# Output projections as plain fp32 matmuls in place of three fp32r products

## What was changed

The fp32 matmul reads the attention output in `hT` and the strip in the ring directly, one matmul for each chunk in place of three. `split_wo` and `split_out` are gone, with their semaphore counts and the buffers `o_high` and `wo_high`. The first tile waits for the strip's load, and each half of a tile for ScalarE's copy. The splits of the QKV projections stay.

```diff
--- before.py
+++ after.py
@@ -135,17 +135,13 @@
             def part(name, shape):
                 return shared.enter_context(nc.sbuf_tensor(name, shape, F32R))
 
-            part("over_val", [P, TILES // 2, D])
-            o_high = part("o_high", [P, 2, KC, P])
+            part("over_val", [P, TILES, D])
             x_low = part("x_low", [P, KC, TILES * P])
             part("over_tokm", [P, TILES // 2, D])
             w_high = [part("w_high_2", [P, KC // 2, STRIP])]
             w_low = part("w_low", [P, 3, KC, STRIP])
             x_high = part("x_high", [P, KC, TILES * P])
             w_high = [part(f"w_high_{i}", [P, KC // 2, STRIP]) for i in range(2)] + w_high
-            part("over_cst", [P, CONST_COLS])
-            part("over_resid", [P, TILES, D])
-            wo_high = part("wo_high", [P, 2, KC, STRIP])
 
 
         with nc.sbuf_tensor("expert_sets", [P, 2, 3, KC * STRIP], F32) as expert_sets:
@@ -407,37 +403,8 @@
             qkv_pos.append([(gs.index(g), sum(gg == g for gg, _ in qkv_jobs[l][:n]), g not in
                              [gg for gg, _ in qkv_jobs[l][n + 1:]]) for n, (g, _) in enumerate(qkv_jobs[l])])
 
-        HALF_STRIPS = 2 * (6 + 2)
-        HALF_INPUTS = [4 + 2 * len(t) for t in TILES_OF]
-
-        def split_wo(eng, l, j):
-
-            st = at[l]["wo", j]
-            for half in range(2):
-                ks = slice(half * KC // 2, (half + 1) * KC // 2)
-                if eng is nc.scalar:
-                    wait_strip(eng, l, st)
-                    eng.wait_ge(s_sc[l], len(units[l]))
-                    eng.copy(wo_high[:, j, ks], strip(l, st)[:, ks]).then_inc(s_whi, 1)
-                else:
-                    eng.wait_ge(s_whi, HALF_STRIPS * l + 12 + 2 * j + half + 1)
-                    eng.tensor_tensor(w_low[:, strips[l][st][4], ks], strip(l, st)[:, ks], wo_high[:, j, ks],
-                                      ALU.subtract).then_inc(s_wlo, 1)
-
-        def split_out(eng, l, m):
-
-            t = TILES_OF[l][m]
-            for half in range(2):
-                ks, cols = slice(half * KC // 2, (half + 1) * KC // 2), slice(t * P, (t + 1) * P)
-                if eng is nc.scalar:
-                    eng.wait_ge(s_oc[l], 2 * m + half + 1)
-                    if m >= 2:
-                        eng.wait_ge(s_wm[l], 2 * (m - 1))
-                    eng.copy(o_high[:, m % 2, ks], hT[:, ks, cols]).then_inc(s_xhi, 1)
-                else:
-                    eng.wait_ge(s_xhi, sum(HALF_INPUTS[:l]) + 4 + 2 * m + half + 1)
-                    eng.tensor_tensor(x_low[:, ks, cols], hT[:, ks, cols], o_high[:, m % 2, ks],
-                                      ALU.subtract).then_inc(s_xlo, 1)
+        HALF_STRIPS = 2 * 6
+        HALF_INPUTS = [4, 4]
 
         def split_weights(eng, l, p, half):
 
@@ -977,14 +944,10 @@
                     act.copy(hT[:, 0:4, t * P:(t + 1) * P],
                              ps[:, 2].rearrange("p (k t) -> p k t", t=P)).then_inc(s_h2A[l], 1)
 
-                split_wo(act, l, 0)
                 turned_out(0)
-                split_out(act, l, 0)
-                split_wo(act, l, 1)
                 for m in range(NT[l]):
                     if m + 1 < NT[l]:
                         turned_out(m + 1)
-                        split_out(act, l, m + 1)
                     if m >= 1:
                         norm2(m - 1)
                         turned_h(m - 1)
@@ -1246,13 +1209,8 @@
                         scale_out(u)
 
 
-                split_wo(dve, l, 0)
-                split_out(dve, l, 0)
                 if l == 0:
-                    normalise_heads(1)
-                split_wo(dve, l, 1)
-                if l == 0:
-                    for m in range(2, TILES):
+                    for m in range(1, TILES):
                         normalise_heads(m)
 
 
@@ -1285,8 +1243,6 @@
                                     ps[:, 3].rearrange("p (k t) -> p k t", t=P)).then_inc(s_h2D[l], 1)
 
                 for m in range(NT[l]):
-                    if m + 1 < NT[l]:
-                        split_out(dve, l, m + 1)
                     add_out(m, 0)
                     add_out(m, 1)
                     norm2(m)
@@ -1665,17 +1621,13 @@
                         j = 2 * m + hf
                         if j >= 2:
                             pe.wait_ge(s_we[l], j - 1)
+                        if m == 0:
+                            wait_strip(pe, l, at[l]["wo", hf])
                         for k in range(KC):
-                            half = k // (KC // 2)
-                            if k % (KC // 2) == 0:
-                                pe.wait_ge(s_xlo, sum(HALF_INPUTS[:l]) + 4 + 2 * m + half + 1)
-                                pe.wait_ge(s_wlo, HALF_STRIPS * l + 12 + 2 * hf + half + 1)
-                            o_low = x_low[:, k, t * P:(t + 1) * P]
-                            high, low = wo_high[:, hf, k], w_low[:, strips[l][at[l]["wo", hf]][4], k, :]
-                            for i, (o_part, w_part) in enumerate(((o_high[:, m % 2, k], high), (o_high[:, m % 2, k], low),
-                                                                  (o_low, high))):
-                                mm = pe.matmul(ps[:, j % 2], o_part, w_part, start=(k == 0 and i == 0),
-                                               stop=(k == KC - 1 and i == 2))
+                            if hf == 0 and k % (KC // 2) == 0:
+                                pe.wait_ge(s_oc[l], 2 * m + k // (KC // 2) + 1)
+                            mm = pe.matmul(ps[:, j % 2], hT[:, k, t * P:(t + 1) * P], strip(l, at[l]["wo", hf])[:, k, :],
+                                           start=(k == 0), stop=(k == KC - 1))
                         mm.then_inc(s_wm[l], 1)
 
                 def logits(m):
```

## The program it belongs to

```python
def diff_attention(h_lat, h_ctx, w_qkv, w_o, ..., lambda_init, cos, sin, ctx_out):   # layer 0
    ...
    def finish(o):
        o = rms_norm(o, subln_g) * (1.0 - lambda_init)
        b, _, n, _ = o.shape
        return o.transpose(0, 2, 1, 3).reshape(b, n, D_MODEL) @ w_o
    y_lat = finish(...)
    y_ctx = finish(...) if ctx_out else None
    return y_lat, y_ctx

def neighborhood_attention(h_lat, h_ctx, w_qkv, w_o, rpb, ctx_out):                  # layer 1
    ...
    y_lat = o.transpose(1, 0, 3, 2, 4).reshape(b, n, D_MODEL) @ w_o
    ...

def reference(...):
    for i in range(DEPTH):
        ...
        hl = modulate(rms_norm(x, norm1_g[i]), sh1, sc1)
        yl, yc = ...                       # mixer i
        x = x + g1 * yl
        hl = modulate(rms_norm(x, norm2_g[i]), sh2, sc2).reshape(b * n, d)
        ...                                # context tokens the same, if a later layer reads them
        y = moe_ffn(...)                   # router, top 2 of 16 experts
        x = x + g2 * y.reshape(b, n, d)
    return rms_norm(x, final_norm_g)
```

## Where the time went without the edit

| | |
|---|---|
| time before, median of 3 | 1325.65 us |
| the profiled execution | 1329.25 us |
| its span | 1327.4 us |
| mean granted TensorE clock | 0.879 |
| TensorE matmul busy | 1000.6 us (75%) |
| VectorE, ScalarE busy | 451.2 us, 390.6 us |
| L1677 (output projections), share of the chain that ended last | 5% |
| L1736 (experts), share of that chain | 14%, and 23% for its weights' DMA |

### Its profile

One profiled execution on the slowest core, in us unless ns is written; L12 is line 12 of the kernel. 1 busy time (PEld: TensorE's weight loads), 2 busy tenths in 40 slices (PEclk: granted clock), 3 DMA queues, 4 the chain that ended last, 5 costly groups with the idle time before them and its releaser, 6 DMA issues.

```text
span 1327.4 us, 24767 instructions
## 1 busy us (share of the span) xinstructions
PE 1000.6 (75%) x9644; PEld 704.9 (53%) x9645; DVE 451.2 (34%) x833; ACT 390.6 (29%) x813; POOL 220.3 (17%) x305
## 2 busy tenths in 40 slices
PE   4699999799695574988996396999994555447791
PEld 1477776455574442656763275886773323224560
DVE  1432321467644310211221648226665101001213
ACT  2442231566521110221222441245551101001222
POOL 2000000000000332342443008000000312112431
PEclk8799999899797787998998598999996778777995
DMA  8665566950207199999798362143008599999912
GB/s 320 219 242 190 195 247 228 363 205 2 96 33 300 65 386 397 380 426 420 308 417 340 137 147 74 64 144 126 1 1 348 223 419 424 424 419 419 396 51 105
DMA packets 93675, 321.93 MB, mean 243 GB/s; under 512 B 21242, under 2 KB 33955, under 8 KB 81331
## 3 DMA queue, kind: packets, MB, share of 16 engines
q1 hardware_dynamic: 86610, 308.53, 60.3%
q0 software_dynamic: 7008, 12.62, 2.7%
HBM read 313.67 MB, written 13.99 MB: 247 GB/s over the span
## 4 chain that ended last, share of the span: by engine, by line
PE 53%; DMA 28%; DVE 10%; issue 4%; SPq 2%; ACT 2%; POOL 0%; POOLq 0%; DVEq 0%; ACTq 0%
PE ps L1539 17%; PE ps L1736 14%; DMA expert_sets<-in_moe_w_up_dram 10%; DMA expert_sets<-in_moe_w_down_dram 8%; DMA expert_sets<-in_moe_w_gate_dram 5%; PE ps L1677 5%; PE ps L1442 4%; PE ps L1466 3%; DVE w_low L461 2%; DMA ring<-in_ada_w_dram 2%; PE ps L1634 2%; PE ps L1572 2%; PE ps L1617 2%; PE ps L1592 2%; DMA expert_rows<-kT,scatter_idx 1%
## 5 line engine op out<-in xcount | busy, mean ns | idle before, releaser
L1736 PE MATMUL ps<-expert_sets,qT 128*32 128x256 f32 x6432 | 395.8, 409 | 154.5 <-DMA expert_sets<-in_moe_w_up_dram 127.9
L1736 PEld LDWEIGHTS ps<-expert_sets,qT 128*32 128x32 f32 x6432 | 255.2, 118 | 294.9 <-issue 202.8
L1401 DVE STREAM_TRANSPOSE qT<-qT 128x256 f32<-128x256 f32 x70 | 45.9, 656 | 413.4 <-PE ps L1736 389.2
L1539 PE MATMUL ps<-w_high,x_high 128*128 128x512 f32 x352 | 143.8, 408 | 18.0 <-DVE w_low L461 12.6
L1539 PE MATMUL ps<-w_low,x_high 128*128 128x512 f32 x352 | 140.3, 399 | 0.0
L1539 PE MATMUL ps<-w_high,x_low 128*128 128x512 f32 x352 | 139.9, 397 | 0.0
L1012 ACT ACTIVATE qT<-ps 128x128 f32<-128x128 f32 x68 | 18.9, 277 | 364.6 <-PE ps L1736 353.4
L461 DVE TENSOR_TENSOR w_low<-ring,w_high 128x2048 fp32r<-128x2048 f32 x24 | 79.9, 3340 | 121.5 <-ACT w_high L458 121.5
L697 POOL MEMSET kT<- 128x128 f32 x2 | 0.4, 209 | 576.3 <-PE ps L1677 576.3
L1539 PEld LDWEIGHTS ps<-w_high,x_high 128*128 128x128 f32 x352 | 68.1, 193 | 42.9 <-issue 17.3
L723 POOL DMA_INDIRECT expert_rows<-kT,scatter_idx x74 | 75.8, 1024 | 71.4 <-POOL scatter_idx L758 37.7
(11 more groups left out here) (193 smaller groups left out, 1233.6 us busy)
## 6 DMA issues: line engine op xcount, KB each, us to landing
expert_sets<-in_moe_w_gate_dram SPq DMA_DIRECT2D x32, 2048.0 KB
expert_sets<-in_moe_w_up_dram SPq DMA_DIRECT2D x32, 2048.0 KB
expert_sets<-in_moe_w_down_dram SPq DMA_DIRECT2D x32, 2048.0 KB
ring<-in_ada_w_dram SPq DMA_DIRECT2D x24, 2048.0 KB, 8.2
ring<-in_diff_w_qkv_dram SPq DMA_DIRECT2D x6, 2048.0 KB, 8.5
ring<-in_na_w_qkv_dram SPq DMA_DIRECT2D x6, 2048.0 KB, 13.8
val<-expert_rows SPq DMA_DIRECT2D x12, 512.0 KB, 4.5
rows<-mod_rows SPq DMA_DIRECT2D x10, 512.0 KB, 6.9
```

Source lines behind the costliest of these rows:

```text
L1401: dve.transpose(blk_inT, blk_in[b].rearrange("p (j k) -> p k j", k=KC)).then_inc(m_xt[l], 1)
L1539: mm = pe.matmul(ps[:, n % 2], x_part[:, k, tok], w_part, start=(k == 0 and i == 0), stop=(k == KC - 1 and i == 2))
L1736: mm = pe.matmul(ps[g * SLOTS:(g + 1) * SLOTS, bank, 0:n_out], lhs_T[:, k, :], weights(k, g), start=(k == 0), stop=(k == n_chunks - 1), sk ...
```

## A guess before measuring

The prediction took TensorE to bound the kernel where the change acts. Its terms, +9.3 - 5.4 - 0.6 + 4.7 - 1.5 = +6.5 us, gave 1332 us, with a range of 1326 to 1337.

## Timing with the edit

The edit cost 0.67% of the run time.

The kernel before takes 1325.82 us (median of 6, 1322.46 to 1328.90), the changed one 1334.19 us (median of 6, 1332.94 to 1336.93): ratio 1.0067 with a 95% interval of 1.0048 to 1.0086, that is +8.4 us by the medians. The ratios in this document are of mean times, with executions more than 1.5% above the fastest of their kernel left out as slow ones, so a few short executions weigh in them and they can differ from the quotient of the medians. The changed kernel's profiled execution took 1332.94 us, its span is 1331.1 us and its mean granted clock 0.882.

A forecast was written before the change was run, and what follows sets the result against it.

The forecast's parts named there:

- a plain fp32 product: Output projections: an fp32 product takes 0.86 us, three fp32r products 0.70 us; a tile about 13.7 us for 11.2.
- In layer 0 the first product: Layer 0's projection start: without the splits it begins near 347 instead of about 352.5, -5.4 us.
- The last tile of layer 0: Layer 0's last tile: no split of its input ahead of the bank's release any more, -0.6 us.
- In layer 1 the distance: Layer 1's projection start: without the splits it moves from 977.14 to about 975.6, -1.5 us.
- One term of the sum: Layer 0's four tiles: from about 46 us to 55, a little of the first at low clock, +9.3 us.
- Layer 1's term: Layer 1's two projection tiles: longer fp32 products take them from 22.65 us to 27.4, +4.7 us.
- The delay was passed on: After each layer's last projection: the expert weights' loads wait for it, so the change in time passes on in full.
- The way to the other side: Freed ScalarE and VectorE avoid more TensorE pauses, fp32 passes overlap better: wins back 9 us, 1323 us; no own chance.

## Afterwards

### Why the prediction was right

The change makes the kernel 8.4 us slower (1325.82 to 1334.19 us, ratio 1.0067, 1.0048 to 1.0086). A second set of ten executions has the medians 8.7 us apart too (1323.44 and 1332.18 us), but with three short executions of the changed kernel in it the ratio of the means is 1.0026 (0.9987 to 1.0065). The forecast was 1332 us, slower, within 1326 to 1337.

**The main cause: a plain fp32 product costs more TensorE time than three fp32r products, and TensorE sets the pace of a tile.** One fp32 product of 128 x 512 takes 13.74/16 = 0.859 us (two recorded instructions of 0.43 us each), three fp32r products take 3 x 0.233 = 0.70 us. A ratio of 3.7 between the two kinds cannot be won by leaving out two of three. The forecast read this from the attention's score products, which the kernel before already made in plain fp32, at 0.86 us each. With all splits kept and the products alone exchanged, the stretches from attention to the router's logits grew from 127.8 to 148.0 us, and three of four executions took 1343.8 to 1346.7 us, 20 us more than before and 10 more than the full change (the fourth took 1326.0 us and left no profile). The Trainium skill ("FP8 and Floating Point Precision", TensorE Precision Notes) says that true fp32 takes four passes through the array; by that the product would cost 4 x 0.233 = 0.93 us, an estimate that takes an fp32r product for one pass, and the trace shows 0.859 us, so the measured ratio of 3.7 is what to count with.

**The splits' removal gives part of it back, at the starts and hardly between tiles.** In layer 0 the first product came 352.86 - 339.8 = 13.1 us after the last attention product and now comes 348.12 - 340.4 = 7.7 us after it: -5.4 us, as forecast. In layer 1 the distance went from 977.14 - 971.0 = 6.1 us to 979.50 - 974.9 = 4.6 us: -1.5 us, as forecast. The last tile of layer 0 lost 0.5 us of waiting (4.25 to 3.74 us between the tiles; 0.6 forecast). VectorE's busy time fell from 451.2 to 426.4 us and ScalarE's from 390.6 to 370.9, and of those 45 us only the 7.4 us named here came back as time; the rest had been hidden behind TensorE.

**One term of the sum was too small, by 1.7 us.** The forecast had +9.3 us for layer 0's four tiles, with a little low clock in the first; they took 56.97 us for 45.99, +11.0 us. The missing 1.7 us are in the last tile: 15.53 us, where the tiles before it took 13.74. In it the granted clock was 0.50, which is 1.2 GHz, for about 3.4 us (stretch in us, its length, busy us of TensorE, of its weight loads, VectorE, ScalarE and GpSimd, granted clock, DMA):

```profile
398.00:400.00 2.00, 2.00 (x11) 1.38 (x11) 1.42 (x3) 0.47 (x1) 0.00 (x0) 0.91 0.00 0
400.00:402.00 2.00, 2.00 (x3) 0.67 (x2) 0.85 (x3) 0.88 (x3) 0.00 (x0) 0.50 0.00 0
402.00:404.00 2.00, 2.00 (x5) 0.92 (x4) 1.97 (x2) 0.00 (x0) 0.00 (x0) 0.73 0.00 0
```

All three profiles of the changed kernel show 15.53 us there, and neither of the two of the kernel before shows such a fall. Ahead of it TensorE had paused 0.9 us, made the 16 small logits products and about 1 us of the tile. The kernel before has the same pause and logits products there and a second pause of 0.5 us, without a fall; with plain products and all splits kept both pauses stand there and the clock falls, around the tile before as well; with 12 further products the changed kernel has the pause and no fall. So the pauses alone don't set it off, and what does stays open. Layer 1's term, 27.4 us for 22.65, was 27.47.

**The sum closes to 0.4 us.** +11.0 - 5.4 - 0.5 + 4.8 - 1.5 = +8.4 us. From the last attention product to the last logits product, both layers together, the profiles give 127.8 and 127.5 us before, 136.6, 136.9 and 136.6 us after: +8.8 us in the two first ones. The 0.4 us between lie behind layer 1's last projection product: from its end to the last logits product it is 15.1 us before and 15.5 us after, for a reason that was not looked for.

**The delay was passed on, as forecast, as far as the scatter lets one see.** The stretches grew by 8.8 us and the time by 8.4 us. In the two first profiles the changed kernel's lag seemed to shrink from 7.2 us behind layer 1's projections to 3.7 us at the end. That was scatter: outside these stretches the two profiles of the kernel before have 1199.6 and 1192.2 us, and the changed kernel's two in ordinary executions 1194.5 and 1198.1 us. With twelve more products in the changed kernel (8.6 us more in the stretches) the rest was 1193.6 us. With the change in layer 1 alone only layer 1's stretch grew, from 43.9 to 47.2 us.

**The way to the other side** was that fewer pauses and better overlap of fp32 passes would win back 9 us. The pauses taken out were those counted, and 0.859 us is no better than the 0.86 us of the attention's products. Single executions of the changed kernel did take 1317 to 1320 us. In the one of them that left a profile (1317.29 us) the reason is another: VectorE's split of a QKV weight got in ahead of GpSimd's bias mask, and the QKV products of layer 1 took 120.7 us in place of 136.9. The kernel before has one execution that short, of 1308.44 us among 39; the changed kernel has 4 among 17. Over all kernels run here, those with plain products in layer 0 have 9 such short executions of 31 (counting those under 1327 us where the main group lies above 1340), those with fp32r products there 1 of 49. The counts were put together afterwards, but they speak for a link with the change, by which the mean over all executions rises by 6.7 us (1323.8 to 1330.5) where the first sets alone give 8.4. The forecast has no such term; what the link is was not tested.

### What to carry to other kernels

Price an fp32 product by one that the kernel already makes in plain fp32, start to start: here it is worth 3.7 fp32r products, so at these prices a three-product split is the cheaper one where TensorE sets the pace and the splitting is hidden. The splits cost at the start of a stage, where nothing hides them (6.9 us here, for both layers). When an unchanged part differs between two profiles, take a second profile of both kernels, and measure the changed part by a stretch between two fixed marks.

### What was not expected of the hardware

The order in which one VectorE instruction and one of GpSimd start goes with some 16 us of this kernel's time: the QKV products of layer 1 take 120.7 us in the one short execution that left a profile, and 136.9 us in an ordinary one of the same kernel, where TensorE waits 12.2 us for the split and its clock, at 1.00 before, is 0.50 in the end of that wait (824 to 830 us) and 0.57 in the 8 us behind it. In the seven profiles of ordinary executions, over all kernels run, VectorE's split (`w_low` from two SBUF operands, 2.29 us alone) starts 0.42 to 1.46 us after GpSimd's bias mask, and two splits in a row then last 29.5 to 30.6 us together; in the one of 1336.8 us they are 15.2 and 15.4 us long, each ending some 2.2 us after one of the two GpSimd instructions (814.25 and 829.56 us). In the one short profile (1317.29 us) the first split starts 0.55 us ahead of the mask and takes 2.29 us, and GpSimd's instruction takes 15.12 us in place of 13.51. The Trainium skill ("SBUF — State Buffer", SBUF: two separate sides) describes the pair of ports that the two engines share as an exclusive lock: where a VectorE instruction has both its inputs in SBUF and the GpSimd one reads SBUF, the one that starts first holds it for the whole instruction. The trace agrees: a split that starts at 822.21 us, amid GpSimd's second instruction, ends at 831.71 us, 2.16 us after that instruction's end at 829.55. Moving the mask away from the splits was not tried, so what sets the order in an execution stays open.

In the changed kernel the granted clock fell to 0.50 inside layer 0's last tile, after it had stood at 1.00 for about 50 us. TensorE had paused 0.94 us ahead of the logits products in front of that tile; ahead of the tile before it had paused 0.90 us in the same place, without a fall. It cost 1.8 us, in the same tile in three profiles of three.
